# A decoder layer's step on one core: rooms of their own for the sample's rows, the convolution's taps spread anew over attention's cycles, the first down matrix loaded ahead

## The chip, the cores and the metric

The kernel runs on one core of a Trainium2 chip. The metric is the device time of one execution in microseconds (us), the median of several runs; less is better. The profile is of one execution and has its own time beside that median. Engines are named as in the profile: PE is TensorE (matrix products and transposes), PEld its weight loads, DVE is VectorE, ACT ScalarE, POOL GpSimd, SP SyncE, which only issues DMAs here. SPq, ACTq and POOLq are the instruction queues of these engines.

## What is computed

One inference step of a decoder layer for a prompt of 1024 rows and a sample group of 8 sequences with 4 rows each, model width 1024, all in float32. Cut to what matters:

```python
hp = modulate(rmsnorm(xp, norm_mix[l]), sh1p, sc1p)
q, k, v, glu = mix_project(hp, w_in[l], q_norm[l], k_norm[l])       # one product, 2560 columns
att = sb_prompt(q, k, v, sb_bias[l])                                # 8 heads of 64, causal
glu_ext = jnp.pad(glu, ((0, 0), (CONV_WIDTH - 1, 0), (0, 0)))
cv = conv_module(glu_ext, conv_w[l], conv_b[l], conv_ln_g[l], conv_ln_b[l])   # 512 channels, width 31
xp = xp + g1p * mix_merge(att, cv, w_out[l])
# the sample group the same, with k_past, v_past = cache[page_table]: 8 pages of 128 rows a sequence
xp = ffn_sublayer(xp, ...)   # 16 experts of width 512, two for each row

def stick_breaking(q, k, v, q_pos, k_pos, bias):
    z = einsum('bqhd,bkhd->bhqk', q, k) * HEAD_DIM ** -0.5 + bias
    log_keep = where(mask, log_sigmoid(-z), 0)
    log_between = cumsum(log_keep, reverse=True) - log_keep
    a = where(mask, exp(log_sigmoid(z) + log_between), 0)
    return einsum('bhqk,bkhd->bqhd', a, v)
```

The step also returns the new rows of k, v and glu, for the prompt and for the sample.

## The kernel before, in words

Each engine has one instruction stream written out by hand, and semaphores order the streams against each other. The stages follow one another: in-projection (to about 360 us), attention (to about 602), output projection with norm and router (to about 742), the sorting of rows to experts (to about 771), the expert stage (to the end).

**In-projection.** Eight tiles of 128 prompt rows, then the 32 sample rows as a ninth tile laid out as four strips of 32 partitions. The rows of q and k (`qk_t`), v (`v_t`) and glu (`glu_t`) have two slots each, in columns 0 to 4095 of the SBUF area `mid`; the sample tile uses slot 0, as the even prompt tiles do. SyncE stores them to memory, counting `kv_st[0]` and `kv_st[1]` by slot (`store_kv`, `store_sample`), and the rows of glu counting `conv_st`. Columns 0 to 4095 of `mid` then become `kT`, the turned key pages of the sample's attention.

**Attention.** 32 units (4 pairs of heads by 8 blocks of 128 queries) in 16 cycles of two units; each cycle has three parts (`SUB`), of up to 4 blocks of keys. For a part, TensorE makes the scores (L1491), ScalarE two sigmoids of them, `keeps` (L1086) and `sigs` (L1099), VectorE a reversed running product, `scan` (L2060), and a product with it, `weigh` (L2070), TensorE turns the result (`turn_a`, L1519), ScalarE evacuates it (L1109) and TensorE multiplies with v (L1531). Beside it, two cycles at a time, goes the attention of one sample sequence b: TensorE turns its eight key pages (`turn_page`, L1541) and ScalarE evacuates them (`evac_page`, L1120), cycle 0 turning pages 0 to 7, each later cycle four of the next sequence; then `scores_s` (L1554), VectorE's `stick_s` (L2076 to L2086), TensorE's `turn_a_s` (L1565) and `values_s` (L1574). Turned parts and turned pages share two PSUM banks in a fixed alternation (`ROUND`), so a page's evacuation can hold up a part and the other way round.

SyncE loads the pages: `load_keys(b)` (L597) and `load_values(b)` (L603), each page's number read from a table by SyncE. Its order at the start is: `load_keys(0)`, the sample rows' stores (L552 to L556), a store of modulation rows (L563), `load_values(0)`, `load_keys(1)` and so on. ScalarE issues the loads of the next pair's q, k and v (`stage_pair`, L385 to L387) ahead of cycles 1, 5 and 9.

**The convolution.** 31 taps, each a multiply-add on VectorE for each of 4 channel blocks, on columns of 256 rows. Rows 0 to 767 are done in the in-projection (`conv_taps`, L1953), but for the last five taps of rows 512 to 767 in channel blocks 2 and 3, ten instructions, which stand ahead of attention's first scan. Rows 768 to 1023 are done inside attention (`conv_tap`, L2108 and L2111), each cycle's taps behind its last `weigh`, as the list `TAPS_BY` says. GpSimd does the sample rows' convolution (L814 to L820) in attention's first cycles, and then sums for the LayerNorm (L825 to L829).

**The expert stage.** Each step takes two half tiles of 64 rows, each with its expert, and the two halves x = 0 and 1 of the weight places `wg_sb` (gate), `wu_sb` (up) and `wd_sb` (down), 2 MB a half. The loads that go on are conditional: a half that holds the right expert already is skipped. Each step computes up, the next step's gate, and down (L1780, L1794). GpSimd gathers the rows by indirect DMAs (`fetch_x`, L862; `gather_x`, L870). Before the change SyncE's order at the start is: gate, wait for the first gathered rows, up, a spare gate (skipped here), wait for the first gate product (`g_mm` 1), the next gate half, down.

## Time and profile before

| | us |
|---|---|
| median of 3 runs | 1249.69 (1249.06 to 1250.74) |
| the profiled execution | 1246.21 |
| its span, first to last instruction | 1244.5 |
| TensorE busy | 1150.9 (92%) |
| VectorE busy | 602.6 (48%) |
| ScalarE busy | 337.2 (27%) |
| GpSimd busy | 252.1 (20%) |

The page's second part, the span in 40 slices of 31 us, each digit a busy share in tenths and PEclk the granted clock of TensorE in tenths:

```profile
PE   6999999999978798998999974899999999999996
DVE  0010867787689988887965357021221221221212
PEclk8999999999988999999999995899999999999999
```

TensorE is at work nearly everywhere. Its idle time lies at the very start, in attention (slices 12 to 19), in the sorting (slices 24 and 25) and at the end.

### The profile page before, as it was taken

Reading aid. Unit: us, or ns where it says so; the run is one execution under the profiler, and the core shown is the slowest. Engines: PE = TensorE matmul, PEld = TensorE weight load, DVE = VectorE, ACT = ScalarE, POOL = GpSimd, SP = SyncE. Lnnn points to the kernel's source line nnn. Section 1 sums busy time; section 2 is a strip of 40 time slices with the busy share of each in tenths; the row PEclk is TensorE's granted clock in tenths of the full one; section 3 lists DMA queues with packets and bytes.
Section 4 is the critical chain, followed back from the end, with each engine's and each line's share of the span. In section 5 each row is a group of like instructions: output and inputs, shape, how many; then the busy total and the mean of one; then the engine's idle time right before and its main releaser. Section 6 shows DMA issues by size and latency. Waiting matters only on the chain.

```text
span 1244.5 us, 19620 instructions
## 1 busy us (share of the span) xinstructions
PE 1150.9 (92%) x6769; PEld 539.9 (43%) x6769; DVE 602.6 (48%) x1161; ACT 337.2 (27%) x713; POOL 252.1 (20%) x312
## 2 busy tenths in 40 slices
PE   6999999999978798998999974899999999999996
PEld 3444444444435566665544443233333333333332
DVE  0010867787689988887965357021221221221212
ACT  2132222122037788887312221000000000000000
POOL 2011101111059500000010001123223233232322
PEclk8999999999988999999999995899999999999999
DMA  9933333322246475654843245997688876977653
GB/s 358 335 134 102 103 102 106 105 81 84 87 150 214 135 225 162 219 159 152 318 144 118 85 150 185 356 398 280 229 283 335 300 286 241 360 252 251 218 215 128
DMA packets 115859, 253.37 MB, mean 204 GB/s; under 512 B 15054, under 2 KB 29518, under 8 KB 114760
## 3 DMA queue, kind: packets, MB, share of 16 engines
q1 hardware_dynamic: 94241, 208.42, 48.1%
q0 software_dynamic: 17568, 39.35, 9.1%
q10 hardware_dynamic: 3984, 4.72, 1.1%
q8 instruction: 41, 0.67, 0.2%
q14 instruction: 25, 0.20, 0.1%
HBM read 399.77 MB, written 39.22 MB: 353 GB/s over the span
## 4 chain that ended last, share of the span: by engine, by line
PE 79%; DVE 6%; DMA 6%; issue 4%; ACT 3%; SPq 0%; POOL 0%; ACTq 0%; DVEq 0%; POOLq 0%
PE bank L1780 20%; PE bank L1457 20%; PE bank L1794 10%; PE bank L1648 8%; PE bank L1437 3%; DMA big<-in_w_gate_dram 2%; PE bank L1491 2%; PE bank L1531 2%; PE bank L1770 1%; PE bank L1313 1%; PE bank L1541 1%; PE bank L1519 1%; DMA big<-in_w_down_dram 1%; DVE big L2060 1%; DMA mid<-in_w_ada_dram 1%
## 5 line engine op out<-in xcount | busy, mean ns | idle before, releaser
L1780 PE MATMUL bank<-big,mid 128*64 128x512 f32 x1232 | 282.2, 598 | 2.0 <-DMA big<-in_w_gate_dram 1.9
L1457 PE MATMUL bank<-big 128*128 128x512 f32 x560 | 249.2, 598 | 0.1
L1457 PEld LDWEIGHTS bank<-big 128*128 128x128 f32 x560 | 103.6, 190 | 131.3 <-issue 131.3
L1953 DVE SCALAR_TENSOR_TENSOR cvT<-low,cw,cvT 128x256 f32<-128x256 f32 x360 | 158.3, 516 | 0.1
L1780 PEld LDWEIGHTS bank<-big,mid 128*64 128x64 f32 x1232 | 87.9, 137 | 159.7 <-issue 158.6
L1794 PE MATMUL bank<-big,mid 128*64 128x512 f32 x608 | 133.7, 592 | 1.1 <-DMA big<-in_w_down_dram 1.1
L2060 DVE TENSOR_TENSOR_SCAN big<-big 128x513 f32<-128x513 f32 (+4 forms) x96 | 91.3, 991 | 15.8 <-ACT big L1086 15.6
L2480 DVE TENSOR_TENSOR xt<-xt,bank 128x512 f32<-128x512 f32 x20 | 13.8, 688 | 152.3 <-ACT xt L1255 152.3
L1794 PEld LDWEIGHTS bank<-big,mid 128*64 128x64 f32 x608 | 44.0, 137 | 87.7 <-issue 87.7
L2499 DVE TENSOR_TENSOR mid<-bank,low 128x512 f32<-128x512 f32 x38 | 24.5, 686 | 115.2 <-PE bank L1794 85.6
L795 POOL TENSOR_TENSOR st<-st,mhalf 128x16 f32<-128x16 f32 (+1 forms) x9 | 25.2, 2801 | 252.6 <-DVE st L1984 243.8
L1250 ACT ACTIVATE mid<-bank 128x512 f32<-128x512 f32 x20 | 12.0, 598 | 208.1 <-PE bank L1770 208.1
L1519 PE MATMUL bank<-identf,big 128*128 128x128 f32 x288 | 45.8, 286 | 15.3 <-ACT mid L1120 10.7
L894 POOL DMA_INDIRECT out_dram<-mid,o_col x19 | 19.1, 1006 | 196.7 <-DVE mid L2501 196.7
L1648 PE MATMUL bank<-mid,cvT 128*128 128x512 f32 x128 | 56.6, 596 | 1.1 <-DVE cvT L2160 1.1
L1648 PE MATMUL bank<-mid,big 128*128 128x512 f32 x128 | 56.9, 596 | 0.0
L1086 ACT ACTIVATE big<-bank,nbb 128x512 f32<-128x512 f32 (+3 forms) x96 | 50.9, 586 | 19.4 <-PE bank L1497 14.5
L2111 DVE SCALAR_TENSOR_TENSOR cvT<-low,cw,cvT 128x256 f32<-128x256 f32 x120 | 51.3, 492 | 0.0
L1099 ACT ACTIVATE big<-bank,bb 128x512 f32<-128x512 f32 (+3 forms) x96 | 51.2, 598 | 0.0
L2070 DVE TENSOR_TENSOR big<-big 128x512 f32<-128x512 f32 (+3 forms) x96 | 50.7, 566 | 0.3
L1267 ACT ACTIVATE mid<-bank 128x512 f32<-128x512 f32 x19 | 11.3, 597 | 144.6 <-PE bank L1787 130.4
L970 ACT ACTIVATE big<-bank,low 128x128 f32<-128x128 f32 x64 | 23.4, 466 | 92.5 <-PE bank L1352 56.8
(341 smaller groups left out, 1344.2 us busy)
## 6 DMA issues: line engine op xcount, KB each, us to landing
big<-in_w_gate_dram SPq DMA_DIRECT2D x42, 2048.0 KB
big<-in_w_up_dram SPq DMA_DIRECT2D x41, 2048.0 KB
big<-in_w_down_dram SPq DMA_DIRECT2D x41, 2048.0 KB
low<-in_w_ada_dram SPq DMA_DIRECT2D x32, 512.0 KB, 4.2
low<-in_cache_v_dram SPq DMA_DIRECT2D x64, 256.0 KB
big<-in_w_in_dram SPq DMA_DIRECT2D x8, 1280.0 KB, 17.2
xt<-in_x_prompt_dram SPq DMA_DIRECT2D x16, 512.0 KB, 4.8
mid<-in_w_ada_dram SPq DMA_DIRECT2D x8, 1024.0 KB, 13.9
```

Source lines behind the costliest of these rows:

```text
L1086: nc.scalar.activation(keep[w][h][:, first:first + n], bank[:, 2 * (i % 2) + h, 0:n], ACT.Sigmoid, scale=-(HD ** -0.5), bias=nbb[:, 2 * pa ...
L1099: nc.scalar.activation(sig[w][h][:, b0 * P:b1 * P], bank[:, 2 * (i % 2) + h, 0:n], ACT.Sigmoid, scale=HD ** -0.5, bias=bb[:, 2 * pair + h: ...
L1437: mm = pe.matmul(bank[:, cc, :], hT[:, 0, k, :], w_in_sb[:, k, cc * 512:(cc + 1) * 512], start=(k == 0), stop=(k == KD - 1))
L1457: mm = pe.matmul(bank[:, 4 if cc == 2 else cc, :], hT[:, s, k, :], w_in_sb[:, k, cc * 512:(cc + 1) * 512], start=(k == 0), stop=(k == KD - 1))
L1519: mm = pe.transpose(bank[:, TURN_BANK["a", 2 * i + h], (kb - b0) * P:(kb - b0 + 1) * P], sig[u % 2][h][:, kb * P:(kb + 1) * P], identf[:, :])
L1648: mm = pe.matmul(bank[:, 2 * (t % 2) + cc, :], cat[:, k % NPAIR, t * P:(t + 1) * P], w_out_sb[:, k, cc * 512:(cc + 1) * 512], start=(k == ...
L1780: mm = pe.matmul(bank[half, 2 * s + w, :], xgT[:, s, k, half], moving, start=(k == 0), stop=(k == KD - 1))
L1794: mm = pe.matmul(bank[half, 6 + w, :], actT[:, s, k, half], wd_sb[:, x, k, w * 512:(w + 1) * 512], start=(k == 0), stop=(k == KF - 1))
L1953: c.put(V.scalar_tensor_tensor(out, src, cw[:, ch, tap:tap + 1], out, ALU.mult, ALU.add))
L2060: V.tensor_tensor_scan(kept, kept, kept, 1.0, ALU.mult, ALU.bypass).then_inc(S["scan_done"], 1)
L2070: V.tensor_tensor(sig[w][h][:, b0 * P:b1 * P], sig[w][h][:, b0 * P:b1 * P], keep[w][h][:, first + b0 * P:first + b1 * P], ALU.mult).then_i ...
L2111: c.put(V.scalar_tensor_tensor(out, x, cw[:, ch, tap:tap + 1], out, ALU.mult, ALU.add))
```

## The change

**Rooms.** The sample's rows get places of their own in `mid` (columns 7168 to 7679): `smp_qk`, `smp_v`, `smp_glu`. The waits of ScalarE and VectorE for a free slot go. The store of the prompt's last glu rows counts `kv_st[1]` now. `evac_page(0)`, the first to write into columns 0 to 4095, waits only for the prompt's stores and no longer for the sample's six; SyncE waits for `conv_st` before it loads the output weights over all of `mid`.

**Taps.** The five late taps of rows 512 to 767 are done one in each of the cycles 0 to 4 (two instructions each), and none ahead of attention. The taps of rows 768 to 1023 that each of the 16 cycles does (four instructions a tap) change from 2 2 2 2 2 1 2 1 2 1 2 1 2 1 2 1 to 1 1 1 1 2 2 2 2 2 2 2 2 2 2 1 1, 26 in either case.

**Down ahead.** At the start of the expert stage SyncE waits for the second up half and then issues the down halves, ahead of its wait for the first gate product and of the next gate half. GpSimd waits for the first gathered rows before it issues the second gather.

```diff
--- before.py
+++ after.py
@@ -184,6 +184,9 @@
         sq_t = mid[:, 5120:6144]
         qT_t = mid[:, 6144:6656]
         kT_t = mid[:, 6656:7168]
+        smp_qk = mid[:, 7168:7168 + 2 * P]
+        smp_v = mid[:, 7168 + 2 * P:7168 + 3 * P]
+        smp_glu = mid[:, 7168 + 3 * P:7168 + 4 * P]
         qkw = sb("qkw", [P, 2, HD])
         GX = TAIL + SEQ
         glu_x = low[:, 0:NCH * GX].rearrange("p (c n) -> p c n", c=NCH)
@@ -523,7 +526,7 @@
                 sp.wait_ge(S["v_done"], t + 1)
                 sp.dma_start(vp_out[t * P:(t + 1) * P, :], v_t[:, s, :]).then_inc(kv_st[s], 16)
                 if t == NTP - 1:
-                    sp.dma_start(new_conv_prompt[0, 0], glu_t[P - TAIL:P, s, :]).then_inc(S["conv_st"], 16)
+                    sp.dma_start(new_conv_prompt[0, 0], glu_t[P - TAIL:P, s, :]).then_inc(kv_st[s], 16)
 
             def store_turned(t):
                 sp.wait_ge(S["q_sb"], t + 1)
@@ -549,13 +552,13 @@
 
                 s = NTP % 2
                 sp.wait_ge(S["qk_done"], NT)
-                sp.dma_start(ks_out.rearrange("b (j n) -> j b n", j=4), qk_t[:, s, P:2 * P]).then_inc(kv_st[s], 16)
+                sp.dma_start(ks_out.rearrange("b (j n) -> j b n", j=4), smp_qk[:, P:2 * P]).then_inc(kv_st[s], 16)
                 sp.wait_ge(S["v_done"], NT)
-                sp.dma_start(vs_out.rearrange("b (j n) -> j b n", j=4), v_t[:, s, 0:P]).then_inc(kv_st[s], 16)
+                sp.dma_start(vs_out.rearrange("b (j n) -> j b n", j=4), smp_v).then_inc(kv_st[s], 16)
                 for j in range(4):
                     sp.dma_start(bass.AP(new_conv_sample.tensor, (TAIL - DS) * CC + j * P,
                                          [[TAIL * CC, DB], [CC, DS], [1, P]]),
-                                 glu_t[NS * j:NS * (j + 1), s, 0:P]).then_inc(S["conv_st"], 16)
+                                 smp_glu[NS * j:NS * (j + 1), :]).then_inc(S["conv_st"], 16)
 
             def store_mods(w):
                 sp.wait_ge(S["late_rows"], w - 1)
@@ -640,6 +643,7 @@
             for landed in rows_stored:
                 sp.wait_ge(landed, 8 * NLATE)
             sp.wait_ge(S["qkT_st"], 32 * NTP)
+            sp.wait_ge(S["conv_st"], 16 * 5)
             sp.wait_ge(S["s_mm"], DB)
             for k in range(KD):
                 sp.dma_start(w_out_sb[:, k, :], w_out[0, k * P:(k + 1) * P, :])\
@@ -699,12 +703,13 @@
             sp.wait_ge(S["spare_in"], N0["spare_in"] + 16)
             sp.dma_start(wg_spare, w_gate[0, bass.ds(e1[0], 1), :, :].rearrange("a (k p) n -> p (a k) n", p=P),
                          cond=e1[0] != 1).then_inc(S["spare_in"], 16)
+            sp.wait_ge(wu_in[1], 16)
+            load_w(wd_sb, w_down, wd_in, e0, (0, None))
             sp.wait_ge(S["g_mm"], 1)
             settle(sp)
             sp.sem_inc(wg_in[0], 16)
             sp.dma_start(wg_sb[:, 1, :, :], w_gate[0, bass.ds(e1[1], 1), :, :].rearrange("a (k p) n -> p (a k) n", p=P),
                          cond=e1[1] != e0[1]).then_inc(wg_in[1], 16)
-            load_w(wd_sb, w_down, wd_in, e0, (0, None))
             sp.wait_ge(S["tiles_ready"], 3)
             pairs_used = sp.value_load(n_pairs[0:1, 0:1], min_val=1, max_val=MP // 2 - 1)
 
@@ -799,7 +804,7 @@
                 pool.wait_ge(S["qk_scaled"], t + 1)
                 if t == 0:
                     pool.wait_ge(S["const_in"], 16 * N_CONST)
-                normed = qk_t[:, t % 2, 0:2 * heads * HD].rearrange("p (w h d) -> p w h d", w=2, d=HD)
+                normed = (qk_t[:, t % 2, :] if t < NTP else smp_qk).rearrange("p (w h d) -> p w h d", w=2, d=HD)
                 pool.tensor_tensor(normed, normed, qkw[:, :, :].unsqueeze(2).broadcast_to([P, 2, heads, HD]), ALU.mult)\
                     .then_inc(S["qk_done"], 1)
             pool.wait_ge(S["glu_sb"], NT)
@@ -897,6 +902,7 @@
                                         bounds_check=SEQ - 1, **FAR).then_inc(out_st[s], 16)
 
             fetch_x(0)
+            pool.wait_ge(xg_in[0], 16)
             fetch_x(1)
             pool.wait_ge(S["tok_ready"], 2)
             for landed, n0 in zip(x1_st, X1_ST0):
@@ -1060,8 +1066,7 @@
             nc.scalar.activation(sg_t[:, s, 0:P], bank[:, 3, P:2 * P], ACT.Sigmoid).then_inc(S["sg_done"], 1)
             act.wait_ge(S["qk_scaled"], NTP)
             nc.scalar.activation(sq_t[:, 0:2 * P], bank[:, 0, 0:2 * P], ACT.Square).then_inc(S["qk_sq"], 1)
-            act.wait_ge(kv_st[s], 32 * (NTP // 2))
-            nc.scalar.activation(v_t[:, s, 0:P], bank[:, 0, 2 * P:3 * P], ACT.Copy).then_inc(S["v_done"], 1)
+            nc.scalar.activation(smp_v, bank[:, 0, 2 * P:3 * P], ACT.Copy).then_inc(S["v_done"], 1)
             evac_post(NTP - 1)
             evac_post(NT - 1)
 
@@ -1111,9 +1116,8 @@
 
             def evac_page(n):
                 if n == 0:
-                    act.wait_ge(kv_st[0], 32 * 5)
-                    act.wait_ge(kv_st[1], 32 * 4)
-                    act.wait_ge(S["conv_st"], 16 * 6)
+                    act.wait_ge(kv_st[0], 32 * (NTP // 2))
+                    act.wait_ge(kv_st[1], 32 * (NTP // 2) + 16)
                 act.wait_ge(S["kt_ps"], 8 + n + 1)
                 act.wait_ge(S["s_mm"], n // NPG)
                 g = n % NPG
@@ -1154,7 +1158,7 @@
                 if c in (1, 5, 9):
                     if c == 1:
                         act.wait_ge(S["qkT_st"], 32 * NTP)
-                        act.wait_ge(kv_st[1], 32 * (NTP // 2))
+                        act.wait_ge(kv_st[1], 32 * (NTP // 2) + 16)
                     else:
                         act.wait_ge(S["pv_mm"], 2 * c - 2)
                     stage_pair(act, (c + 3) // 4)
@@ -1361,7 +1365,8 @@
                 if t < 2:
                     pe.wait_ge(S["st_sb"], 1 + 2 * NCH * t)
                 for ch in range(NCH if t < NTP else 1):
-                    mm = pe.transpose(bank[:, 7, ch * P:(ch + 1) * P], glu_t[:, s, ch * P:(ch + 1) * P], identf[:, :])
+                    gated = glu_t[:, s, ch * P:(ch + 1) * P] if t < NTP else smp_glu
+                    mm = pe.transpose(bank[:, 7, ch * P:(ch + 1) * P], gated, identf[:, :])
                 mm.then_inc(S["post_ps"], 1)
                 if t == NTP:
                     return
@@ -1379,7 +1384,7 @@
                 pe.wait_ge(S["q_sb"], NTP)
                 pe.wait_ge(S["k_sb"], NTP)
                 for j in range(2):
-                    pe.transpose(bank[:, 5 + j, 0:P], qk_t[:, NTP % 2, j * P:(j + 1) * P], identf[:, :])\
+                    pe.transpose(bank[:, 5 + j, 0:P], smp_qk[:, j * P:(j + 1) * P], identf[:, :])\
                         .then_inc(S["post_ps"], 1)
 
             pe.wait_ge(S["cT_sb"], 1)
@@ -2007,7 +2012,7 @@
             dve.wait_ge(S["sg_done"], NT)
             dve.wait_ge(S["mm_chunk"], MM_ALL)
             dve.wait_ge(S["post_ps"], 3 * (NTP - 2) + 1)
-            V.tensor_tensor(glu_t[:, s, 0:P], bank[:, 3, 0:P], sg_t[:, s, 0:P], ALU.mult)\
+            V.tensor_tensor(smp_glu, bank[:, 3, 0:P], sg_t[:, s, 0:P], ALU.mult)\
                 .then_inc(S["glu_done"], 1)
             dve.wait_ge(S["qk_sq"], NT)
             c.wait()
@@ -2025,8 +2030,7 @@
             dve.wait_ge(S["qk_rstd"], NT)
             dve.wait_ge(S["v_done"], NT)
             dve.wait_ge(S["post_ps"], 3 * (NTP - 2) + 3)
-            dve.wait_ge(kv_st[s], 32 * (NTP // 2))
-            V.tensor_tensor(qk_t[:, s, 0:2 * P].rearrange("p (h d) -> p h d", d=HD),
+            V.tensor_tensor(smp_qk.rearrange("p (h d) -> p h d", d=HD),
                             bank[:, 0, 0:2 * P].rearrange("p (h d) -> p h d", d=HD),
                             st[:, 32:36].unsqueeze(2).broadcast_to([P, 4, HD]), ALU.mult)\
                 .then_inc(S["qk_scaled"], 1)
@@ -2043,7 +2047,6 @@
                                     qTs[pp, h // 2, :].rearrange("p (b n) -> p b n", b=DB)))
             c.wait()
             dve.sem_inc(S["qbd_done"], 1)
-            conv_part(NTP - 1, 3)
             c.reset()
 
             def scan(i):
@@ -2123,7 +2126,7 @@
                 V.tensor_reduce(ln_s[j][:, 0:n], ln_a[:, :, 0:n].rearrange("p c n -> p n c"), AX_X, ALU.add)\
                     .then_inc(S["ln_sum2"], 1)
 
-            TAPS_BY = [2 * cy - max(0, (cy - 4) // 2) for cy in range(CYCLES + 1)]
+            TAPS_BY = [max(cy, min(2 * cy - 4, CYCLES + cy - 6)) for cy in range(CYCLES + 1)]
             assert TAPS_BY[-1] == CW - 5
 
             for cy in range(CYCLES):
@@ -2142,6 +2145,8 @@
                 weigh(3 * cy + 2)
                 if cy == CYCLES - 1:
                     ln_sum2(0)
+                if cy < CW - LATE_TAP:
+                    conv_taps(NTP // 2 - 2, (2, 3), LATE_TAP + cy, LATE_TAP + cy + 1)
                 for tap in range(TAPS_BY[cy], TAPS_BY[cy + 1]):
                     conv_tap(tap)
                 if cy == CYCLES - 2:
```

## Rows read from the trace of the kernel before

**Rows 1.** Timeline of PE, 360 to 500: start, us, instruction, [idle before <-releaser].
```profile
377.04 1.94 PE L1519 MATMUL bank<-identf,big 128*128 128x128 f32 x8 [7.98 <-ACT mid L1120]
...
393.58 1.04 PE L1541 MATMUL bank<-identf,big 128*128 128x128 f32 x8
...
410.41 1.06 PE L1541 MATMUL bank<-identf,mid 128*128 128x128 f32 x8 [0.97 <-ACT big L1109]
...
422.46 0.44 PE L1565 MATMUL bank<-identf,big 128*128 128x128 f32 x2 [3.18 <-DVE big L2086]
...
428.15 1.07 PE L1541 MATMUL bank<-identf,big 128*128 128x128 f32 x8 [1.19 <-ACT big L1109]
...
468.86 1.06 PE L1541 MATMUL bank<-identf,mid 128*128 128x128 f32 x8 [0.97 <-ACT big L1109]
...
483.35 1.06 PE L1541 MATMUL bank<-identf,big 128*128 128x128 f32 x8 [1.19 <-ACT big L1109]
```

**Rows 2.** Timeline of ACT at the start of attention.
```profile
376.30 1.08 ACT L1120 ACTIVATE mid<-bank 128x512 f32<-128x512 f32 x2 [7.29 <-issue]
```

**Rows 3.** Timeline of SP, value pages and the next sequence's first key pages.
```profile
381.32 4.05 SPq L603 DMA_DIRECT2D low<-in_cache_v_dram  x8
...
386.99 4.01 SPq L597 DMA_DIRECT2D big<-in_cache_k_dram  x4
```

**Rows 4.** Timeline of DVE at the start of attention.
```profile
366.72 5.77 DVE L1953 SCALAR_TENSOR_TENSOR cvT<-low,cw,cvT 128x256 f32<-128x256 f32 x10
372.63 2.55 DVE L2060 TENSOR_TENSOR_SCAN big<-big 128x512 f32<-128x512 f32 x2
```

**Rows 5.** Groups of DVE by line, 433 to 599: count | busy us, mean ns | idle before <-releaser.
```profile
L2060 DVE TENSOR_TENSOR_SCAN big<-big 128x513 f32<-128x513 f32 (+4 forms) x72 | 64.9, 941 | 15.6 <-ACT big L1086 15.6
...
L2111 DVE SCALAR_TENSOR_TENSOR cvT<-low,cw,cvT 128x256 f32<-128x256 f32 x70 | 28.6, 474 | 0.0
```

**Rows 6.** Timeline of PE, sorting and first expert steps.
```profile
768.46 1.97 PE L1770 MATMUL bank<-identf,mid 128*128 128x128 f32 x8 [1.78 <-DMA mid<-h_d,x_col]
...
792.88 1.08 PE L1780 MATMUL bank<-cvT,mid 128*64 128x512 f32 x1 [5.81 <-DMA big<-in_w_gate_dram]
...
826.32 4.08 PE L1794 MATMUL bank<-big,mid 128*64 128x512 f32 x18 [1.06 <-DMA big<-in_w_down_dram]
```

**Rows 7.** Line L597's instruction that starts at 386.99, issue to landing.
```profile
DMA to landing us min/median/max: 5.3/5.3/5.3
```

**Rows 8.** DMA issues 362 to 420, first and last of `stage_pair`: KB, us to landing.
```profile
big<-qT_d ACTq DMA_DIRECT2D x1, 512.0 KB, 5.2
...
big<-out_dram ACTq DMA_DIRECT2D x1, 512.0 KB, 11.7
```

**Rows 9.** Windows: us, busy PE, PEld, DVE, ACT, POOL (x), PEclk, DMA share, GB/s.
```profile
776.00:778.00 2.00, 2.00 (x12) 0.81 (x10) 0.00 (x0) 0.00 (x0) 1.57 (x2) 1.00 0.12 28
786.00:788.00 2.00, 1.07 (x6) 0.14 (x2) 0.73 (x1) 0.00 (x0) 0.00 (x0) 1.00 1.04 383
792.90:796.30 3.40, 3.40 (x8) 1.07 (x10) 0.00 (x0) 0.00 (x0) 0.00 (x0) 0.50 1.02 414
```

**Rows 10.** Timeline of POOL, the sample rows' convolution.
```profile
396.05 8.57 POOL L818 TENSOR_TENSOR cvT<-cvT,big 128x128 f32<-128x128 f32 x1
```

**Rows 11.** Issue to landing of the gathers: lines L862 (two) and L870 (twenty).
```profile
DMA to landing us min/median/max: 7.4/7.6/7.7
...
DMA to landing us min/median/max: 4.8/7.6/8.6
```

**Rows 12.** Timeline of SP at the start of the expert stage.
```profile
768.61 0.37 SPq L689 DMA_DIRECT2D big<-in_w_up_dram  x1
...
779.56 0.38 SPq L705 DMA_DIRECT2D big<-in_w_gate_dram  x1
...
780.27 0.37 SPq L689 DMA_DIRECT2D big<-in_w_down_dram  x1
```

**Rows 13.** Line L597, all 64 key pages, issue to landing.
```profile
DMA to landing us min/median/max: 2.5/3.0/7.2
```

## The prediction

> **What bounds the kernel now.** I read the page first: TensorE is busy for 92% of the span and runs without a gap through the in-projection, the output projection and most of the expert stage. So the change can only act where TensorE stands still. I went to the windows for the stretches with idle time, to TensorE's timeline for what ended each idle time, and then to the queue of whoever ended it.
>
> At the start of attention TensorE turns two key pages and then waits 7.98 us, until 377.04, for ScalarE [rows 1]. ScalarE's evacuation of the first page starts at 376.30 after 7.29 us in which the profile shows nothing that held it ("issue") [rows 2]; in the code those are the waits of `evac_page(0)` on the sample rows' stores, which SyncE issues just ahead of the value pages of 381.32 [rows 3]. VectorE is nearly as late: ten late taps from 366.72 (5.77 us), then the first scan from 372.63 [rows 4]. Two causes end within a microsecond of each other; the change takes away both.
>
> In the cycles behind it the last turns of cycles 2 and 3 start at 410.41 and 428.15, 17.74 us apart. The same two places one pair later stand at 468.86 and 483.35, 14.49 us apart. The 3.25 us more are one wait, 3.18 us at 422.46 for VectorE's `stick_s` [rows 1]. From cycle 4 on the same pattern returns every four cycles and is set by TensorE and ScalarE in turn: VectorE there idles 15.6 us before its scans over twelve cycles [rows 5].
>
> In the expert stage three waits matter: 1.78 us at 768.46 for the first gathered rows, 5.81 us at 792.88 for the gate matrix of the second step, 1.06 us at 826.32 for a down matrix [rows 6].
>
> **The start of attention.** Without the ten taps the first scan can start at 366.7 instead of 372.6, 5.9 us earlier. Its products follow in the old spacing, so that the first turn of attention, ready before at about 376, is ready at about 370.0. ScalarE can take the page at 369.0, when its third `keeps` ends, since the stores still waited for are the prompt's, older by 15 us. TensorE goes on at 370.0 instead of 377.04: **7.0 us ahead**.
>
> That lead meets the next pages. `load_keys(1)` stands on SyncE's queue behind the sample stores, eight reads of page numbers and `load_values(0)`: value pages from 381.32, the first key page of the second sequence at 386.99 [rows 3]. None of this waits for an engine that gets faster, so it stays where it is. That key page took 5.3 us to land [rows 7], at 392.3, and TensorE turned it at 393.58 [rows 1]: only 1.3 us of slack today. TensorE would want it at 386.6. ScalarE's `stage_pair` (1.5 MB, landing 5.2, 7.7 and 11.7 us after issues 0.45 us apart, one behind the other [rows 8]) moves 7 us forward too, from beside the key pages to beside the value pages. The value pages then finish about a microsecond later and the key page lands at about 393.4; the bound without that contention is 392.3. So TensorE waits near 7 us there instead, and the lead is **back to 0**. I take +0 with the ends -1.3 (landing as before) and +0.5.
>
> Such a wait also costs clock. After 5.81 us of idling the next 3.4 us ran at a granted clock of 0.50, which is 1.2 GHz [rows 9]. Before the change the engine stood at full clock at 393.58, with the slow part behind it. At half clock for 3.4 us it loses up to 1.7 us; part of that lies beside waits for the next pages and ScalarE. I take **+1.2**, ends 0 and +2.2.
>
> The lead still serves VectorE. It does 18 tap instructions fewer before cycle 4 (ten ahead, and two fewer in each of cycles 0 to 3: four for one tap and two late ones instead of eight). At 0.58 us each [rows 4] that is 10 us, though in cycles 1 and 2 part of it turns into waiting for ScalarE. In cycle 2 its scans follow `keeps`, as TensorE is where it was, and it ends the cycle about 1.7 us sooner by today's durations. That alone takes 1.7 of the 3.18 us at 422.46. The rest hangs on GpSimd: an add of 128 columns took 8.57 us from 396.05 on [rows 10], while VectorE ran without a pause. With VectorE idle for some 4 us around 395 to 399, GpSimd's convolution and sums end sooner, and cycle 3's short scans run at their uncontended pace. I take all of the excess, **-3.2**, ends -1.5 and -3.25.
>
> The Trainium skill, SBUF — State Buffer, section "SBUF: two separate sides", says that the two engines share a port pair by an exclusive lock and that the loser blocks for the whole instruction. By that rule the 8.57 us are a blocked start and go once VectorE pauses, so the sum would have the -3.2; if contention cost every instruction the same, it would have the -1.5.
>
> **The taps given to later cycles.** Cycles 5, 7, 9, 11 and 13 get one tap more, four instructions of 0.41 us (28.6 us for 70 [rows 5]), 1.6 us; cycle 4 gets the last two late ones, 0.8 us; cycle 14 gets one tap less. Together 7.4 us over twelve cycles with 15.6 us of idling before the scans [rows 5]: hidden, **0**. If that cover were gone, a cycle would cost its 1.6 us, 8 us in all. Cycle 14's lighter load gives nothing, since VectorE waits there for TensorE's mean.
>
> **The rooms.** The new places for the sample's rows drop VectorE's and ScalarE's waits on older stores, which had landed; 0. The added wait of SyncE before the output weights is on stores over 200 us old; 0. Attention in all: 0 + 1.2 - 3.2 = **-2.0 us**, ends -6 and +1.2.
>
> **The expert stage.** GpSimd now holds the second gather until the first has landed. The two took 7.4 to 7.7 us; the ones in the loop 4.8 to 8.6, median 7.6 [rows 11], and a load of 2 MB runs beside the first in either order. I take **-0.3** off the 1.78 us, ends 0 and -1.8.
>
> The down matrix's one half (the other is held already; 2.1 MB) goes out when the up half has landed instead of after the first gate product. The up half went out at 768.61 [rows 12], and the traffic is down to a share of 0.12 in 776 to 778 [rows 9]: landed at about 777. The second gather now runs beside it, 0.5 MB, +1.3 us at 383 GB/s [rows 9]. So the down half goes out at 778.2. The gate half that TensorE waits for goes out at 779.56 as before (down followed at 780.27 [rows 12]): it can't go sooner, its place is read until then. Down is ahead by 1.4 us only, and one queue's transfers land one behind the other [rows 8]. So the gate half must wait for 2.1 MB more, 5.5 us at 383 GB/s, from which the 1.4 us go: +4.1 in strict order. In the old order some of the down half moved beside the gate half; counting up to 0.7 MB of it (1.7 us) gives +2.4. I take **+3.5**: it lands near 796.4 instead of 792.88. The clock had fallen in either case, so this adds nothing. The down half itself is first used at about 802, so to have it early buys nothing.
>
> What comes back is the wait at 826.32: those loads end one after another on a full queue, and TensorE now comes later than they. **-1.1**. The stage in all: -0.3 + 3.5 - 1.1 = **+2.1**, ends -3 and +3.5.
>
> **Sum.** -2.0 + 2.1 = +0.1 us. The profiled execution took 1246.21 us (span 1244.5), 3.5 us under the median of 1249.69, so it becomes 1246.3, and the median **1249.8**.
>
> **Rivals.** (1) *The early issue fills idle DMA time.* If the first gather lands near the loop's best 4.8 us, the up half starts 3 us sooner, the down half starts near 774, and the gate half lands by 791, 1.7 us ahead instead of 3.5 behind; with 1.8 us at 768.46 and less of the slow clock the stage gives -2 to -3. Time: 1249.7 - 2.0 - 2.5 = 1245.2. For it: the DMA engines idle from 776 to 780. Against: the median of such gathers. Chance 0.22. (2) *The key pages are in time.* If value and staged transfers hardly disturb each other and the key page lands by 389.5 (2.5 us after issue, the least of all 64 pages [rows 13]), the lead holds 4 us and no clock is lost: 1249.7 - 4.0 - 3.2 + 2.1 = 1244.6. Against: 2 MB of value pages ahead of it on the queue. Chance 0.08. (3) *Slower: the wait of the second expert step decides.* The place is 792.88; with the down half ahead in strict order it costs 4.1, and if the up half lands after the first gate product (779.0), both loads go out late and it costs 5. It decides once the down half goes out less than about 4 us ahead of the gate half. With half of the 3.18 us at 422.46 left and the clock's 2.2 lost, attention gives back +0.7: 1249.7 + 0.7 + 3.5 = 1253.9. Chance 0.25. (4) *Nothing happens*: either room or order doesn't change what waits, as the next wait ends in the same microsecond. That is in the forecast's own case, chance 0.45, its range 1247.3 to 1252.1.
>
> **Chances.** This kernel's measurement tells 0.2%, 2.5 us, from no change. Faster 0.30 (cases 1 and 2), same 0.45, slower 0.25. The range takes in the rivals' times but for their outer ends: 1244.5 to 1254.
>
> **What would show it.** Right: TensorE's first turn of weights at about 370; a new wait of 5 to 8 us for the ninth key page, ended by DMA near 393; a granted clock of 0.5 behind it; no wait before `turn_a_s` in cycle 3; the four-cycle pattern still 55.2 us long; the wait for the gate matrix 8 to 11 us instead of 5.81, the one for the down matrix gone. Wrong: a key page landing by 390, a gate half landing before 792 counted from the gather, or new waits for VectorE in cycles 6, 8 or 10.

## The result and the profile after

| | before | after |
|---|---|---|
| median of 18 runs each, us | 1249.28 | 1250.74 |
| profiled execution, us | 1246.21 | 1252.19 |
| its span, us | 1244.5 | 1250.2 |

The ratio of the runs is 1.0023, with a 95% interval of 1.0012 to 1.0034: about 2.9 us slower, between 1.5 and 4.2 (the two medians alone are 1.5 us apart). That lies inside the range of 1244.5 to 1254.0. By the ratio it is just past the 0.2% to which the likeliest case ("same", 1249.8) reached; the interval takes in both "same" and "slower".

TensorE's timeline of the kernel after, attention's first cycles (start and duration in us, what ended the idle time in brackets). The two key pages and turns answer to [rows 1]; this execution entered attention 1.11 us earlier than the one of before (its first scores start at 360.53, those of before at 361.64), so 1.11 is to be added before two places are compared.

```profile
369.16 1.97 PE L1524 MATMUL bank<-identf,big 128*128 128x128 f32 x8 [2.45 <-DVE big L2073]
...
393.31 1.97 PE L1546 MATMUL bank<-identf,big 128*128 128x128 f32 x8 [7.42 <-DMA big<-in_cache_k_dram]
...
397.47 1.77 PE L1546 MATMUL bank<-identf,big 128*128 128x128 f32 x8
...
411.62 1.07 PE L1546 MATMUL bank<-identf,mid 128*128 128x128 f32 x8 [0.97 <-ACT big L1114]
...
420.44 0.44 PE L1570 MATMUL bank<-identf,big 128*128 128x128 f32 x2
...
426.13 1.84 PE L1546 MATMUL bank<-identf,big 128*128 128x128 f32 x8 [1.19 <-ACT big L1114]
...
427.90 1.98 PE L1496 MATMUL bank<-big 64*128 64x512 f32 x4
...
441.07 1.12 PE L1546 MATMUL bank<-identf,mid 128*128 128x128 f32 x8 [0.40 <-ACT big L1114]
```

The first turn is 6.8 us ahead (369.16 + 1.11 against 377.04). The ninth key page then ends a new wait of 7.42 us; TensorE stands 0.8 us behind the kernel before at that page, and eight transposes take 1.97 us instead of 1.04. At 411.62 it is 2.3 us behind. The wait for `stick_s` is gone at 420.44, and at 426.13 TensorE is 0.9 us ahead (428.15 in [rows 1]). At that very place the clock falls, and at 441.07 it is 0.7 us behind again (before 441.46).

VectorE's last instruction of that `stick_s`, first before, then after:

```profile
421.92 0.49 DVE L2086 SCALAR_TENSOR_TENSOR big<-big 128x260 f32<-128x260 f32 x1
```

```profile
419.23 0.49 DVE L2089 SCALAR_TENSOR_TENSOR big<-big 128x260 f32<-128x260 f32 x1
```

It ends at 422.41 and at 419.72, which is 420.83 with the 1.11 added: VectorE is 1.6 us sooner. TensorE reaches its turn at 419.28 before (422.46 less the wait of 3.18) and at 421.55 after (420.44 + 1.11), 2.3 us later. So the wait of 3.18 us went for two reasons, VectorE's 1.6 us and TensorE's own 2.3 us of lateness.

ScalarE's and SyncE's timelines of the kernel after: the first page is taken at once ([rows 2] had 376.30), and SyncE's page loads stand where they stood ([rows 3]: 381.32 and 386.99, less 1.11).

```profile
367.69 1.18 ACT L1124 ACTIVATE mid<-bank 128x512 f32<-128x512 f32 x2
```

```profile
380.19 4.13 SPq L606 DMA_DIRECT2D low<-in_cache_v_dram  x8
385.97 4.01 SPq L600 DMA_DIRECT2D big<-in_cache_k_dram  x4
```

The windows of the kernel after (from and to, length, then busy time and instructions of PE, PEld, DVE, ACT, POOL, then PEclk, DMA share, GB/s):

```profile
393.00:397.00 4.00, 3.69 (x18) 2.87 (x18) 0.69 (x2) 2.27 (x6) 3.37 (x9) 0.50 1.04 381
397.00:400.00 3.00, 2.91 (x16) 1.97 (x14) 3.00 (x6) 2.02 (x4) 2.61 (x6) 0.68 0.08 27
423.00:426.00 3.00, 1.55 (x16) 0.91 (x14) 3.00 (x5) 3.00 (x8) 0.00 (x0) 1.00 0.00 0
426.00:430.00 4.00, 3.87 (x14) 2.09 (x14) 4.00 (x9) 1.35 (x3) 0.00 (x0) 0.57 0.00 0
...
480.00:484.00 4.00, 2.43 (x25) 1.73 (x24) 4.00 (x7) 3.35 (x9) 0.00 (x0) 1.00 0.02 4
484.00:488.00 4.00, 4.00 (x51) 2.22 (x54) 3.98 (x10) 2.66 (x6) 0.00 (x0) 0.57 0.00 0
```

The half clock behind the ninth page was foreseen; those of 426 to 430 and 484 to 488 were not, each worth 1.6 us. From there on attention runs as before, the four-cycle pattern 55.24 us long.

The expert stage, TensorE's timeline of the kernel after (before: 1.78, 5.81 and 1.06 us in [rows 6]) and below it SyncE's, which answers to [rows 12]:

```profile
769.20 1.97 PE L1775 MATMUL bank<-identf,mid 128*128 128x128 f32 x8 [1.29 <-DMA mid<-h_d,x_col]
...
797.76 1.09 PE L1785 MATMUL bank<-cvT,mid 128*64 128x512 f32 x1 [9.31 <-DMA big<-in_w_gate_dram]
...
830.71 1.51 PE L1799 MATMUL bank<-big,mid 128*64 128x512 f32 x6 [0.67 <-DMA big<-in_w_down_dram]
```

```profile
769.35 0.37 SPq L693 DMA_DIRECT2D big<-in_w_up_dram  x1
...
779.04 0.39 SPq L693 DMA_DIRECT2D big<-in_w_down_dram  x1
780.97 0.39 SPq L711 DMA_DIRECT2D big<-in_w_gate_dram  x1
```

The down half goes out 1.9 us ahead of the gate half, and the wait for the gate half (the product at 797.76) has grown by 3.5 us.

The profiled executions differ by 5.7 us of span: -1.1 before attention begins, +2.35 from there (the start of the scores) to the first gathered rows, without the gather's 0.5, -0.5 at the gather, +3.5 from there to the gate wait at 937.73 (before 933.46), and 1.5 at the end, where the last instructions took 6.87 us instead of 5.40 at a lower clock. The first and the last are differences of two executions, not of the kernels.

### The profile page after: what moved, and what is told of

Its sections match the earlier page's. It is cut to its first block, busy times and chain, and to the rows that moved or that the text cites. A ratio compares the mean times of both kernels' runs of the same rounds, so it can differ in the third digit from the quotient of the medians.

```text
span 1250.2 us, 19619 instructions
## 1 busy us (share of the span) xinstructions
PE 1157.5 (93%) x6769; PEld 542.3 (43%) x6769; DVE 599.8 (48%) x1161; ACT 338.3 (27%) x713; POOL 245.9 (20%) x312
## 3 DMA queue, kind: packets, MB, share of 16 engines
q10 hardware_dynamic: 3984, 4.72, 1.1%
## 4 chain that ended last, share of the span: by engine, by line
PE 81%; DMA 6%; DVE 4%; ACT 4%; issue 3%; SPq 2%; ACTq 0%; POOL 0%; POOLq 0%; DVEq 0%
PE bank L1785 20%; PE bank L1462 20%; PE bank L1799 10%; PE bank L1653 8%; PE bank L1442 3%; DMA big<-in_w_gate_dram 3%; PE bank L1496 2%; PE bank L1536 2%; PE bank L1546 2%; PE bank L1524 2%; PE bank L1775 1%; PE bank L1317 1%; DMA big<-in_w_down_dram 1%; PE bank L1579 1%; PE bank L1559 1%
## 5 line engine op out<-in xcount | busy, mean ns | idle before, releaser
L2063 DVE TENSOR_TENSOR_SCAN big<-big 128x513 f32<-128x513 f32 (+4 forms) x96 | 90.1, 978 | 12.8 <-ACT big L1091 12.8
L1271 ACT ACTIVATE mid<-bank 128x512 f32<-128x512 f32 x19 | 11.4, 598 | 148.3 <-PE bank L1792 141.2
L1496 PE MATMUL bank<-big 64*128 64x512 f32 (+3 forms) x192 | 45.5, 552 | 3.2 <-ACT big L1104 2.0
```

Of the source, the lines that this page charges most:

```text
L1496: mm = pe.matmul(bank[:, 2 * (i % 2) + h, 0:n], stage[64 * h:64 * h + 64, s, 0, qb * P:(qb + 1) * P], stage[64 * h:64 * h + 64, s, 1, b0 * ...
L2063: V.tensor_tensor_scan(kept, kept, kept, 1.0, ALU.mult, ALU.bypass).then_inc(S["scan_done"], 1)
```

## Experiments

Each was run beside the kernel before on the same chip: the first four with 35 runs of it (median 1249.61), the second four with 29 (1248.67), the last four with 22 (1248.79).

**The change without its expert part.** The three edits of the expert stage undone.

```diff
-            sp.wait_ge(wu_in[1], 16)
-            load_w(wd_sb, w_down, wd_in, e0, (0, None))
             sp.wait_ge(S["g_mm"], 1)
...
+            load_w(wd_sb, w_down, wd_in, e0, (0, None))
             sp.wait_ge(S["tiles_ready"], 3)
...
-            pool.wait_ge(xg_in[0], 16)
```

> The whole change but for the expert stage, whose order of loads is as before. Theory 1 (attention gains 1 to 2 us, the expert stage costs 3): 1.0 to 2.0 us faster than before, and the gate matrix's wait is back at 5.8 us. Theory 2 (the taps given to later cycles cost more than the front gives, by a clock that falls in cycles 3 and 7): as slow as the whole change, 1 to 3 us slower than before.

1247.45, ratio 0.9984 (0.9970 to 0.9999): 2.0 us faster, as the first theory had it. The trace repeats that of the change: first turn at 369.06, 7.50 us for the ninth page at 393.29, no wait for `stick_s`, gate wait 4.55 us.

**The expert part alone**, the same three edits on the kernel before.

> The kernel before with the change's three edits to the expert stage alone. Theory 1: the gate matrix's wait goes from 5.8 to about 9.5 us, the run is 3 us slower than before. Theory 2: within 1 us of before, since what is waited for sooner is not waited for later.

1251.88, ratio 1.0022 (1.0007 to 1.0037); the gate wait is 9.69 us. So the expert part alone loses as much as the whole change, 2.8 us (0.9 to 4.6).

**Down right behind up.** The expert part without SyncE's wait for the up half: down goes out 3.3 us behind up, 8.5 us ahead of gate.

```diff
-            sp.wait_ge(wu_in[1], 16)
             load_w(wd_sb, w_down, wd_in, e0, (0, None))
```

> As expert_only, but SyncE doesn't wait for the up half: the down half goes out right behind it, near 769 instead of 779. Theory 1 (what counts is by how much down is ahead of the gate half): the idle DMA time from 776 to 780 is used, the down half is in by about 782, the gate matrix's wait falls to 1 to 3 us, the run is 2 to 5 us faster than before. Theory 2 (any transfer ahead of the gate half delays it by its own length): the wait stays near 9 us, the run 3 us slower.

1250.24, ratio 1.0002 (0.9986 to 1.0017); the gate wait is 5.22 us. The head start takes the loss away, but earns nothing: neither expectation held.

**Key pages sooner.** Rooms and taps, and SyncE's order changed: `load_keys(0)`, the store of the sample's v, `load_values(0)`, `load_keys(1)`, and only then the stores of the sample's k and glu and of the modulation rows. The cut leaves out that the store of k now counts `conv_st`, and the waits that count these stores.

```diff
...
             load_keys(0)
-            store_sample()
-            store_mods(NADA - 1)
+            sp.wait_ge(S["v_done"], NT)
+            sp.dma_start(vs_out.rearrange("b (j n) -> j b n", j=4), smp_v).then_inc(kv_st[NTP % 2], 16)
             load_values(0)
-            with sp.Fori(1, DB) as b:
-                load_keys(b)
-                load_values(b)
+            load_keys(1)
+            store_sample()
+            store_mods(NADA - 1)
+            with sp.Fori(2, DB) as b:
+                load_values(b - 1)
+                load_keys(b)
+            load_values(DB - 1)
...
```

> As rooms_taps, but SyncE issues the second sequence's key pages ahead of the sample rows' stores of k and glu and of the modulation rows, which nobody waits for any more: these pages go out 4 to 5 us sooner. Theory 1 (the new wait is SyncE's order of issues): the wait for the ninth key page falls from 7.4 to 2 to 4 us, the clock stays up behind it, the run is 4 to 7 us faster than before. Theory 2 (the transfers themselves take that long, the DMA engines being full): the page lands no sooner than 392, the run is as rooms_taps.

**1244.22, ratio 0.9957 (0.9943 to 0.9971)**, 5.4 us faster than before and the best ratio of all twelve. TensorE's timeline of this kernel, and SyncE's below it:

```profile
371.01 1.97 PE L1523 MATMUL bank<-identf,big 128*128 128x128 f32 x8 [2.17 <-DVE big L2072]
...
390.00 0.66 PE L1545 MATMUL bank<-identf,big 128*128 128x128 f32 x4 [2.72 <-DMA big<-in_cache_k_dram]
...
418.40 0.44 PE L1569 MATMUL bank<-identf,big 128*128 128x128 f32 x2 [1.59 <-DVE big L2088]
```

```profile
377.36 4.55 SPq L603 DMA_DIRECT2D low<-in_cache_v_dram  x8
...
383.29 3.64 SPq L597 DMA_DIRECT2D big<-in_cache_k_dram  x4
```

This execution entered attention 0.7 us later than before's. The ninth page goes out 4.4 us sooner by that count, and of the wait 2.72 us are left. That the clock would stay up behind it, as the first theory added, did not hold: it is 0.50 in 392 to 394. And with the lead kept, a wait for `stick_s` is back (1.59 us at 418.40).

**The taps alone, and the rooms alone**, each on the kernel before, with the edits of the change's diff for that part.

> Before with the taps' new places alone; the sample rows keep their old slots. Theory (two causes end together at the start of attention, the stores' wait and the taps): ScalarE still waits for the sample's stores, so its first evacuation stays at about 376.3 and TensorE's first turn comes at most 0.7 us before the 377.04 of before, but the 3.2 us wait for `stick_s` in cycle 3 goes, since it was VectorE's ten late taps and fuller first cycles: about -2.5 us, ratio 0.998. Rival (the stores had landed long before, the profile's 'issue' is something else): the first turn comes at about 370 with this edit alone, and the rest is as with rooms and taps, ratio 0.998 too, but with a wait of about 7 us for the ninth key page.

> Before with the sample's rooms alone; the taps stay where they were. Theory: the stores' wait is gone, but VectorE's ten taps (5.8 us) still stand ahead of the first scan, so the first turn comes at about 376, -1 us, and the waits for the ninth key page (none) and for `stick_s` in cycle 3 (3.2 us) stay: ratio 0.999 to 1.000. Rival (the rooms alone are worth what rooms and taps are): the first turn at about 370, the `stick_s` wait gone.

Taps alone: 1248.09, ratio 0.9995 (0.9985 to 1.0005). Rooms alone: 1249.60, ratio 1.0009 (0.9995 to 1.0023). ScalarE's and TensorE's timelines with the taps alone:

```profile
374.61 1.09 ACT L1120 ACTIVATE mid<-bank 128x512 f32<-128x512 f32 x2 [7.29 <-issue]
```

```profile
375.35 1.94 PE L1519 MATMUL bank<-identf,big 128*128 128x128 f32 x8 [9.22 <-ACT mid L1120]
...
419.57 0.44 PE L1565 MATMUL bank<-identf,big 128*128 128x128 f32 x2 [1.64 <-DVE big L2085]
```

and with the rooms alone:

```profile
368.64 1.18 ACT L1122 ACTIVATE mid<-bank 128x512 f32<-128x512 f32 x2
```

```profile
375.88 1.97 PE L1522 MATMUL bank<-identf,big 128*128 128x128 f32 x8 [7.72 <-DVE big L2072]
...
422.97 0.44 PE L1568 MATMUL bank<-identf,big 128*128 128x128 f32 x2 [2.45 <-DVE big L2088]
```

They entered attention 1.69 and 0.15 us earlier than before's, so the first turn came at 377.04 with the taps alone, exactly as before, and at 376.03 with the rooms alone. Each cause alone holds the place: with the taps alone the same 7.29 us of "issue" stand ahead of ScalarE's evacuation, with the rooms alone the page is taken at 368.64 and TensorE waits for VectorE. Both must go for the 6.8 us. The `stick_s` wait went only halfway with the taps alone (to 1.64 of 3.18) and to 2.45 with the rooms alone.

**The up half held behind the gate half**, on the kernel with down right behind up.

```diff
                 sp.wait_ge(S["u_mm"], t + 1)
+                if first:
+                    sp.wait_ge(wg_in[1], 32)
                 settle(sp)
                 load_w(wu_sb, w_up, wu_in, nxt, now)
```

> The kernel with the down half issued right behind the up half (1250.24), and in addition SyncE waits for the gate half of the second step to land before it issues the next up halves. In that kernel the gate half went out at 780.86 and landed at about 793.5, and in those 12.7 us the DMA engines moved about 5.0 MB, while only 3.9 MB (0.8 left of up and down, 1.0 of two gathers, 2.1 of the gate half) had gone out ahead of it or with it. Theory (loads of one queue share its bandwidth, so the up half issued 8 us behind the gate half took some 1.1 MB from it): the gate half lands about 2.8 us sooner, the wait is 2 to 3 us instead of 5.2, the time about 1247.5, unless the up half, which then lands near 796.5, is waited for. Rival (loads of one queue land one behind the other, as the prediction has it): the hold changes nothing at that wait, 5.2 us, 1250.

1248.70, ratio 1.0003 (0.9988 to 1.0018). The wait is 5.74 us, not 2 to 3: the theory fell. The profile's table of queues for the time from the gate half's issue to its landing in this kernel (q1 is SyncE's loads, q0 GpSimd's indirect DMAs; packets, MB, share of 16 engines) shows 3.30 MB on SyncE's queue with the hold and 3.35 MB without it. What I had left out is GpSimd's queue: 1.89 MB, not the 1.0 of two gathers. The same table for before, from 779.56 to 792.88:

```profile
DMA packets 1778, 4.69 MB, mean 352 GB/s; under 512 B 123, under 2 KB 123, under 8 KB 1777
## 3 DMA queue, kind: packets, MB, share of 16 engines
q1 hardware_dynamic: 1219, 2.83, 61.2%
q0 software_dynamic: 558, 1.85, 37.2%
```

and for after, from 780.97 to 797.76:

```profile
DMA packets 2328, 6.34 MB, mean 378 GB/s; under 512 B 139, under 2 KB 139, under 8 KB 2327
## 3 DMA queue, kind: packets, MB, share of 16 engines
q1 hardware_dynamic: 1827, 4.72, 74.0%
q0 software_dynamic: 500, 1.61, 26.6%
```

**All orders together:** key pages sooner, down right behind up, the up half held.

> Everything that the runs point to: rooms, taps, SyncE's value and key pages of the first two sequences ahead of the sample's other stores (1244.22), and the down half right behind the up half with the next up halves held until the gate half has landed. Theory of shared bandwidth: 1244.2 - 2.7 = about 1241.5, ratio 0.9935. Rival (loads land one behind the other): 1244.5, ratio 0.996.

1244.34 (five runs, 1239.09 to 1244.73), ratio 0.9966 (0.9953 to 0.9979). The median is that of the key pages sooner, as the rival had it.

**The opposite order.** On the kernel before: SyncE issues down only when the gate half has landed; then also GpSimd's gathers for the third and fourth step held until then.

```diff
+            sp.wait_ge(wg_in[1], 32)
             load_w(wd_sb, w_down, wd_in, e0, (0, None))
             sp.wait_ge(S["tiles_ready"], 3)
...
             pool.wait_ge(S["xg_ps"], 1)
+            pool.wait_ge(wg_in[1], 32)
             gather_x(2, 0, 2)
```

> Before, and SyncE waits for the gate half of the second step to land before it issues the down half and what follows: the opposite order of the change. In before, between the issue of the gate half (779.56) and its landing (792.88) SyncE's queue moved 2.83 MB and GpSimd's queue 1.85 MB; 2.10 MB of it are the gate half, 0.73 MB the down half. Theory A (the DMA engines' bandwidth is shared by all that is in flight, GpSimd's gathers included): without the 0.73 MB the gate half lands 1.8 us sooner, the wait is about 4.0 us instead of 5.81, and the down half, out at 791 and landed at about 797, is in time for 802: -1.8 us or a little more with the clock, ratio 0.9985. Theory B (loads of one queue land strictly one behind the other, the prediction's upper case): the down half took nothing from the gate half; the wait stays 5.8 us, ratio 1.000. Rival C: the down half comes too late and TensorE waits for it instead at 802: ratio 1.001.

> The same, and GpSimd holds its gathers of rows for the third and fourth step (0.5 MB each, first used at 813 and 837) until the gate half has landed. Theory A: 1.0 MB less in flight, another 2.5 us: the gate half lands 4.3 us sooner than in before, the wait is 1 to 2 us, ratio 0.9965. Theory B: the queues don't disturb each other; the wait is that of the run without the hold, and the ratio too. Rival: the gathers come out at another time at the cost of the next loads, and a wait appears at about 813 or 826.

Down held: 1254.39, ratio 1.0048 (1.0029 to 1.0067), gate wait 4.89 us. TensorE does not wait for the down half at 802, where the rival had it, but 2.69 us for the next up halves (814.88) and 1.92 us for a down matrix (832.67). Gathers held too: 1253.02, ratio 1.0045 (1.0027 to 1.0063). The wait fell to 2.14 us, nearly what shared bandwidth foretold, and the kernel was slower than before all the same. TensorE's timeline of the second one, the waits ended by a DMA:

```profile
768.24 1.97 PE L1772 MATMUL bank<-identf,mid 128*128 128x128 f32 x8 [1.28 <-DMA mid<-h_d,x_col]
...
789.05 0.83 PE L1782 MATMUL bank<-cvT,mid 128*64 128x512 f32 x1 [2.14 <-DMA big<-in_w_gate_dram]
...
799.83 7.09 PE L1796 MATMUL bank<-big,mid 128*64 128x512 f32 x32 [1.26 <-DMA big<-in_w_down_dram]
...
811.17 6.34 PE L1782 MATMUL bank<-big,mid 128*64 128x512 f32 x16 [4.25 <-DMA big<-in_w_up_dram]
...
838.07 3.65 PE L1782 MATMUL bank<-big,mid 128*64 128x512 f32 x16 [0.80 <-DMA big<-in_w_up_dram]
```

The debt moved: 4.25 us for the next up halves, and 16 products that took 6.34 us instead of 3.65 behind it, since the clock had fallen there as well (0.57 over these 6.34 us).

**The same with the key pages sooner, then with all of GpSimd's gathers held:**

> Rooms, taps, the key pages sooner (1244.2), and the expert stage of the run before this one. Theory A: 1244.2 - 4.3 = 1240, ratio 0.992. Theory B: 1244 to 1244.5, ratio 0.996. If the down half now decides: 1243.

> The same, and GpSimd also holds the rows that the first result is added to (another 0.85 MB in flight before the gate half lands), wanted at about 809. Theory A: the gate half lands at 2.1 MB / 0.4 = 5.5 us plus some 1.5 us after its issue, before TensorE asks for it: the wait is gone, another 1 to 2 us. Rival: the rows for the first result, three gathers of some 7 us one behind the other, come too late and hold VectorE's result and later TensorE: the same as without it, or up to 1 us worse.

1249.82, ratio 1.0003 (0.9991 to 1.0016), and 1253.18, ratio 1.0037 (1.0022 to 1.0052). The first met none of its three expectations (1240 to 1244.5): the key pages' gain was gone. In the second no DMA ends TensorE's wait for the gate half any more (0.94 us, ended by VectorE), and 8.52 us stand at the next up halves.

One table puts the twelve and the two kernels together. The stage is measured from the turn of the first gathered rows to the product that waits for a gate matrix near 933 (each profiled execution its own), the gate half from issue to TensorE's first use; MB is what each queue moved in that time. The last column is the mean busy share of the DMA engines over the first 60 us of the stage.

| order in the expert stage | stage, us | gate half, us | MB SyncE / GpSimd | gate wait, us | DMA share |
|---|---|---|---|---|---|
| before | 165.0 | 13.32 | 2.83 / 1.85 | 5.81 | 0.95 |
| the same order, four other kernels | 164.6 to 165.4 | 12.1 to 13.0 | 2.63 to 2.93 / 1.50 to 1.78 | 4.55 to 5.45 | 0.95 to 0.96 |
| after | 168.5 | 16.79 | 4.72 / 1.61 | 9.31 | 0.91 |
| expert part alone | 167.3 | 17.19 | 4.72 / 1.71 | 9.69 | 0.93 |
| down right behind up | 164.1 | 12.69 | 3.35 / 1.66 | 5.22 | 0.97 |
| and up held (alone; with key pages sooner) | 164.1; 164.0 | 13.21; 12.42 | 3.30 / 1.89; 3.13 / 1.77 | 5.74; 4.90 | 0.97; 0.99 |
| down held | 170.4 | 12.42 | 2.10 / 1.58 | 4.89 | 0.89 |
| and two gathers held (alone; key pages sooner) | 169.8; 171.0 | 9.67; 10.16 | 2.10 / 0.70; 2.10 / 0.52 | 2.14; 2.64 | 0.92; 0.89 |
| and all gathers held | 174.0 | 8.46 | 2.10 / 0 | none | 0.88 |

At its two ends the table says that the gate half comes the sooner, the less is in flight with it: 16.8 us with 6.3 MB, 8.5 us with its own 2.1 MB. In between it doesn't: 5.0 MB and 3.7 MB took 12.7 and 12.4 us. And the length of the stage doesn't follow that wait at all. It goes with the last column: the three kernels at 0.97 to 0.99 have the shortest stages, the change and its expert part stand at 0.91 and 0.93, the four with held loads at 0.88 to 0.92. In the change the share is lost not at SyncE's wait for the up half (778 to 780 is slack in before as well, 119 against 47 GB/s) but later: 0.86 and 0.93 from 30 to 40 and from 40 to 50 us behind the first turn, where before has 1.05 and 1.04. That an idle DMA engine is the cause and not only the companion of a longer stage, no run shows. Down right behind up has a stage 0.9 us shorter than before's; the medians (ratios 1.0002, 1.0003) don't show even that.

## Why the prediction was right and where it was wrong

**The start of attention** came as predicted: first turn 6.8 us ahead (forecast 7.0), by two causes that end together, which the runs with one part each show. The lead was eaten at the ninth key page, by a wait of 7.42 us (forecast 5 to 8). That it was the page's place on SyncE's queue was shown by moving it: 1244.22 instead of the 1247.45 of rooms and taps. The page landing in time, rival (2), did not come about; even with SyncE's new order 2.72 us of the wait were left.

**The price of that wait was mis-sized.** I took +0 for the page and +1.2 for the clock behind it, ends -1.3 to +0.5 and 0 to +2.2. Measured: the page 0.8 us later, and 2.3 us in all at 411.62, so 1.5 for the rest. The step that failed is the landing of the page behind the staged transfers, which I priced at no loss: I counted 6.4 us from issue to landing, and it took 7.3. That it was the staged transfers that lengthened it was not separated from the value pages ahead of it.

**The `stick_s` wait** was taken at -3.2 as VectorE's gain, beside the +1.2, as if the two were independent. The wait did go, and 411.62 to 426.13 is 3.2 us shorter than the same stretch before. But VectorE brought only 1.6 us of it, near the sum's smaller end of -1.5; the rest is TensorE's own lateness, which a wait swallows. Where TensorE was less late or on time, part of the wait stayed: 1.64 us with the taps alone, and 0.73 to 1.69 us in the four kernels with the key pages sooner. Had the page and the clock cost only the 1.2 us of the forecast, VectorE's 420.83 would have decided, and the gain there would have been 1.6 us and not 2.0 (an estimate from these rows).

Whether GpSimd's 8.57 us [rows 10] were one blocked start was not tried by a run. The traces fit it: the longest instruction of that stretch took 8.57 us with the rooms alone, 7.71 with the taps alone, 2.79 in the change and 2.80 with the key pages sooner, and each time it ended 0.2 to 0.3 us after VectorE came to a pause (404.47 against 404.15, 400.88 against 400.60, 390.52 against 390.29, 392.39 against 392.16). That agrees with the rule of the Trainium skill that the prediction weighed (SBUF — State Buffer, "SBUF: two separate sides"), an exclusive lock by which the loser blocks for the whole instruction. The -3.2 that the sum had by that rule does not follow, as VectorE gained half of it.

**Attention as a whole** was forecast at -2.0. Without the two dips of the clock the profile has -0.9 (+2.3 - 3.2); with them +2.35. The run without the expert part has -2.0 us by its ratio (-3.7 to -0.1), while the change (1.0023) against the expert part alone (1.0022) has none. So the sign of the forecast may be right, and its size lies at the favourable end of what was measured. The four later taps were hidden, as said.

**The later gate half** was the right place and the right sign. Forecast +3.5; measured from the first gathered rows it is 28.56 us instead of 24.42, +4.1, the figure that rival (3) gave for strict order. Set against this one execution of before, 3.5 of it lie between issue and first use (16.79 instead of 13.32) and 0.7 in a later issue (11.77 us behind the first turn instead of 11.10). That 0.7 is not the change's: the four other kernels with the old order have 11.4 to 11.9, the expert part alone 11.3. Against all five of the old order (12.1 to 13.3 us from issue to first use, mean 12.8) the change's 16.8 and the 17.2 of its expert part are about 4 us more, all of it behind the issue. The working for strict order rested on a head start of 1.4 us; it was 1.9, which would give 3.6, so that 4.1 agrees with rival (3) by some luck. The 0.7 MB of the down half that I counted beside the gate half in the old order is 0.73 MB in the table of queues. What I didn't count is GpSimd's queue, 1.85 MB in before and 1.61 in after, nearly the same in both, so that it changes the difference little.

**The down wait** was forecast to go, -1.1. It is 0.67 us (0.76 with the expert part alone), so 0.4 came back. The gather gave -0.5 (forecast -0.3) in these two executions; but the kernels without GpSimd's hold had 1.27 to 1.78 us there, those with it 1.23 to 1.33, so less than that is the hold's.

**The sum.** Expert stage forecast +2.1, measured 3.5 - 0.5 = +3.0 in the profile and +2.8 by the ratio of that part alone (0.9 to 4.6). Attention forecast -2.0, measured about -2 to 0. So the likeliest case had the right waits at the right places, with the gate half (0.6 us), the down wait (0.7) and the key page with its clock (1.1) undersized, all on the same side, and the gain at the gather undersized by 0.2; that carries +0.1 to +2.3. That `stick_s` came out at its -3.2 all the same is luck, since the lateness that was missing from one term filled the other. The other 0.6 us to the measured 2.9 lie within its interval (1.5 to 4.2) and were not traced to a place. The lower ends of the two stages, -6 and -3, are wider than the ends of their terms add up to (-4.6 and -0.5). The direction that came out, slower, is that of rival (3), whose place (the wait of the second expert step) and price (4.1) were the ones measured; its attention, +0.7, was not.

## What to carry to other kernels

Before an engine is freed at one place, ask which load its next instruction needs and what stands ahead of that load's issue: here 6.8 us of lead were worth 2 us at most until SyncE's queue was reordered, and 5.4 us with it. A gain and a loss on the same path are not two terms: what TensorE loses ahead of a wait shortens the wait (here 2.3 us late, 3.2 us less waiting, 0.9 us gained). Where the DMA engines are the limit, count the bytes in flight on all queues, from the issue of the critical load to its landing. To hold loads back until another has landed brought that one sooner only when GpSimd's gathers were held too, and in all four kernels that did it the stage was 5 to 9 us longer. And compare a profile with several executions of before: terms of 0.7 us here were the difference of two executions.

## What the runs showed of the hardware

**The clock can fall behind very short waits.** In the window 420 to 430 the granted clock (the sixth of the figures behind the length, PEclk) was 1.00 in before and 0.66 to 0.83 in other executions whose attention is the same code. First before, then the expert part alone, then the kernel with the down half held, whose attention is before's too:

```profile
420.00:430.00 10.00, 5.96 (x43) 3.56 (x43) 9.83 (x17) 5.53 (x13) 1.87 (x4) 1.00 0.00 0
```

```profile
420.00:430.00 10.00, 7.46 (x43) 4.73 (x43) 9.83 (x18) 5.31 (x13) 1.53 (x4) 0.83 0.00 0
```

```profile
420.00:430.00 10.00, 7.36 (x38) 4.71 (x39) 9.83 (x18) 4.06 (x10) 1.47 (x4) 0.66 0.00 0
```

With SyncE's old order of pages, 7 of 10 profiled executions had such a dip (4 of the 7 with the old taps, all 3 with the new ones); with the key pages sooner none of 4 had one there, though two of these had one in 480 to 490 (0.83 and 0.90). Just ahead of it TensorE is at work for about half the time (1.55 of 3 us in 423 to 426), and its waits are of 1.2 us at most in the kernel after. In the kernel after each dip cost 1.6 us. That the new order avoids it there may be part of its 5.4 us; no run separated that.

**What loads behind another in the same queue cost it stays open.** In before SyncE's queue moved 2.83 MB from the issue of the gate half to its first use, 0.73 MB more than the gate half; in the last 1.9 us, from 791 on, it moved 0.64 MB. With the down half held only the gate half was on that queue, and there the queue moved 0.08 MB from 792 until the product began at 794.97. So much of the 0.73 MB can have moved while the gate half's last packets were on their way. What it cost isn't shown: without it the gate half took 12.42 us, within the 12.1 to 13.3 of the five kernels with it.
